# A decoder layer on one core: two weight loads moved ahead of a phase boundary, weight splits and one VectorE order moved with them, and one expert's load freed of a wait

**Profile.** One profiled execution on the slowest core, in us unless ns is written; L12 is line 12 of the kernel. 1 busy time (PEld: TensorE's weight loads), 2 busy tenths in 40 slices (PEclk: granted clock), 3 DMA queues, 4 the chain that ended last, 5 costly groups with the idle time before them and its releaser, 6 DMA issues. The chain is left out here.

```text
span 1492.8 us, 21043 instructions
## 1 busy us (share of the span) xinstructions
PE 1380.6 (92%) x8471; PEld 984.4 (66%) x8471; DVE 581.7 (39%) x1302; ACT 560.3 (38%) x1065; POOL 102.1 (7%) x131
## 2 busy tenths in 40 slices
PE   6999999999999999999999999999986888788877
PEld 5888887787888887666667888855543444444432
DVE  6455565432531154656677556311111011101117
ACT  6524355222322146444552355433322222223223
POOL 0000000000000000000000011211111111111100
PEclk9999999999999999999999999999999899989999
DMA  6111111112234333112137754899999999999998
GB/s 185 43 29 43 29 29 43 30 32 72 84 99 114 107 86 130 57 36 71 36 121 230 266 191 164 312 414 416 415 416 417 416 416 416 416 416 416 416 404 340
DMA packets 130432, 312.52 MB, mean 209 GB/s; under 512 B 31120, under 2 KB 77200, under 8 KB 113184
## 3 DMA queue, kind: packets, MB, share of 16 engines
q1 hardware_dynamic: 118304, 285.96, 51.3%
q0 software_dynamic: 12032, 25.22, 4.4%
HBM read 283.81 MB, written 41.98 MB: 218 GB/s over the span
## 5 line engine op out<-in xcount | busy, mean ns | idle before, releaser
L2362 PE MATMUL ps<-r,m_xT 128*64 128x256 f32 x2048 | 256.2, 407 | 64.7 <-DMA r<-in_w 63.4
L130 PE MATMUL ps<-uTh,h_wh 128*128 128x512 f32 (+3 forms) x696 | 263.8, 379 | 4.4 <-DVE uTl L566 2.4
L131 PE MATMUL ps<-uTl,h_wh 128*128 128x512 f32 (+3 forms) x696 | 256.0, 368 | 0.0
L132 PE MATMUL ps<-uTh,h_wl 128*128 128x512 f32 (+3 forms) x696 | 255.8, 367 | 0.0
L2362 PEld LDWEIGHTS ps<-r,m_xT 128*64 128x64 f32 x2048 | 151.4, 146 | 152.0 <-DMA r<-in_w 71.9
L130 PEld LDWEIGHTS ps<-uTh,h_wh 128*128 128x128 f32 (+1 forms) x696 | 129.4, 186 | 28.7 <-DVE uTl L566 4.3
L2282 DVE TENSOR_TENSOR m_prod<-m_sig,ps 128x128 f32<-128x128 f32 x64 | 18.4, 288 | 332.8 <-ACT m_sig L2253 332.8
L132 PEld LDWEIGHTS ps<-uTh,h_wl 128*128 128x128 f32 (+1 forms) x696 | 129.4, 186 | 20.1
L131 PEld LDWEIGHTS ps<-uTl,h_wh 128*128 128x128 f32 (+1 forms) x696 | 129.6, 186 | 19.4 <-issue 0.2
L2346 PE MATMUL ps<-r,m_hT 128*64 128x512 f32 x512 | 122.4, 598 | 1.3 <-DVE m_hT L2286 0.9
L2243 ACT ACTIVATE m_y<-ps,gate 64x512 f32<-64x512 f32 x128 | 87.4, 683 | 80.0 <-PE ps L2346 78.4
(11 more groups left out here) (360 smaller groups left out, 2097.9 us busy)
## 6 DMA issues: line engine op xcount, KB each, us to landing
r<-in_w SPq DMA_DIRECT2D x190, 1024.0 KB, 24.1
h_w<-in_w_in SPq DMA_DIRECT2D x37, 512.0 KB, 4.2
gates<-h_sg POOLq DMA_DIRECT2D x16, 512.0 KB, 2.9
r<-y_moe SPq DMA_DIRECT2D x8, 1024.0 KB, 17.7
br_gate<-gates SPq DMA_DIRECT2D x14, 512.0 KB, 4.9
e_wo<-in_w_out SPq DMA_DIRECT2D x4, 1024.0 KB, 6.8
f_x<-in_x SPq DMA_DIRECT2D x8, 512.0 KB, 4.9
h_mid<-f_x SPq DMA_DIRECT2D x8, 512.0 KB, 4.4
```

The source lines that it names most:

```text
L130: pe.matmul(out, lh, rh, start=start, stop=False)
L131: pe.matmul(out, lh, rl, start=False, stop=False)
L132: return pe.matmul(out, ll, rh, start=False, stop=stop)
L2362: ins = pe.matmul(bank(UP_BANK + e % 2, 0, DE, CAP * f, CAP * (f + 1)).rearrange("p (r f) -> p r f", r=2), xT[i % 2][:, j, CAP * k:CAP * ( ...
```

**Starting point.**

- time, median of 3: 1494.65 us (1493.65 to 1495.77)
- profiled execution: time: 1494.65 us
- profiled execution: span: 1492.8 us
- TensorE busy: 1380.6 us (92%)
- VectorE busy: 581.7 us (39%)
- ScalarE busy: 560.3 us (38%)
- granted TensorE clock, mean: 0.98
- HBM traffic: 218 GB/s over the span

**Reference program.**

```python
def reference(x, meta_tokens, ...):          # x (1, 1024, 1024) float32, 16 meta tokens put ahead
    u = rmsnorm(h); proj = u @ w_in          # MLA latents, HGRN2 inputs, two gates
    o_mla = mla_branch(...)                  # 8 heads, causal attention, 128-query blocks
    o_hg = hgrn2_branch(...)
    merged = gate_m * (o_mla @ w_br_mla) + gate_h * (o_hg @ w_br_hgrn)
    h = h + merged @ w_out
    h = h + hier_moe(rmsnorm(h), ...)        # top-1 of 8 groups, top-2 of its 8 experts; 64 experts
    return rmsnorm(h)[:, N_META:]
```

**Modification.**

- `w_br_mla` tiles 2 and 3 (`load_w(DK + 2)`, `load_w(DK + 3)`) are loaded at the end of the first phase instead of the start of the second. Each waits for the split of the tile that held its buffer (8 and 9), and SyncE waits for both to land before it leaves the phase.
- The split of tile 8 moves from the last step (k = 31) to step k = 29 on ScalarE and VectorE; that of tile 9 stays in the last step.
- In VectorE's stream at step k = 30, the exception for the last step goes: the multiplication for half 0 now comes ahead of the maximum for half 1, as in every other step.
- The load of the stored products into `M` is cut from two transfers of 1.5 MB into twelve of 256 KB.
- In the second phase the weights of expert 6 (3 MB) no longer wait for the landing of the first row gather (`g.x_in[0]`).

```diff
@@ attention_part, sync
+            sp.wait_ge(wl_ok, DK + 1)
+            load_w(DK + 2)
             sp.wait_ge(f_mm, 2 * DK)
             for b in range(2):
                 sp.wait_ge(stored[b], 16 * (DK // 2 - 1))
-            for q in range(2):
-                sp.dma_start(g.M[q][:, 2:DK, :], g.gates[D + 2 * P:2 * D, q * 512:(q + 1) * 512].rearrange("(n p) t -> p n t", p=P)
-                             ).then_inc(m_in, 16)
+            for n in range(2, DK):
+                for q in range(2):
+                    sp.dma_start(g.M[q][:, n, :], g.gates[D + n * P:D + (n + 1) * P, q * 512:(q + 1) * 512]).then_inc(m_in, 16)
+            sp.wait_ge(wl_ok, DK + 2)
+            load_w(DK + 3)
             sp.wait_ge(m_gate_in, 32)
             sp.wait_ge(late_gate_in, 32)
-            sp.wait_ge(m_in, 32)
+            sp.wait_ge(m_in, 32 * (DK - 2))
             for b in range(2):
-                sp.wait_ge(w_in[b], 16 * (DK // 2 + 1))
+                sp.wait_ge(w_in[b], 16 * (DK // 2 + 2))
@@ attention_part, scalar
-                if i % 4 == 1 and 5 <= k < len(steps) - 3:
+                if i % 4 == 1 and k >= 5:
                     split_high(act, (k + 3) // 4)
                 elif k == len(steps) - 1:
-                    split_high(act, DK)
                     split_high(act, DK + 1)
@@ attention_part, vector
-                if k + 2 == len(steps):
-
-                    peak(k + 1, 1)
-                    normed(k + 1, 0)
-                    normed(k + 1, 1)
-                elif more:
+                if more:
                     normed(k + 1, 0)
                     peak(k + 1, 1)
                     normed(k + 1, 1)
...
-                if i % 4 == 1 and 5 <= k < len(steps) - 3:
+                if i % 4 == 1 and k >= 5:
                     split((k + 3) // 4)
                 elif k == len(steps) - 1:
-                    split(DK)
                     split(DK + 1)
@@ merge_part, sync
         def load_w(n):
-            if n >= 4:
-                sp.wait_ge(wl_ok, n - 3)
+            sp.wait_ge(wl_ok, n - 3)
...
         load_out(0)
-        load_w(2)
-        load_w(3)
         load_out(1)
@@ merge_part, scalar
         def high(n):
             act.wait_ge(mm_ok, done(n - 2, 1))
-            act.wait_ge(w_in[n % 2], 16 * (n // 2))
+            if n >= 4:
+                act.wait_ge(w_in[n % 2], 16 * (n // 2 - 1))
@@ output_part, sync
             store_h(TT - 1)
-
-            sp.wait_ge(g.x_in[0], 16)
             g.load_up(sp, 6, 6)
             g.load_down(sp, 6, 6)
```

**Effect.** Run time went up by 0.58%.

| | before | after |
|---|---|---|
| time, median | 1494.65 us (1493.65 to 1495.97) | 1503.21 us (1501.85 to 1505.22) |
| ratio to before, 95% interval | | 1.0058 (1.0047 to 1.0070) |
| span of the profiled execution | 1492.8 us | 1502.5 us |
| TensorE busy | 1380.6 us | 1383.1 us |
| HBM traffic over the span | 218 GB/s | 217 GB/s |

The kernel became slower by 8.6 us, 0.58%. The work is the same (312.52 MB are moved in both); what changed is when it happens.

What follows compares the result with a forecast made beforehand. The prediction took the work behind the boundary as bound by TensorE, then by the experts' transfers, passing the shift on: 1.3 + 0.5 + 2.1 = plus 3.9 us, with expert 6's load at zero. It forecast 1498.4 us, range 1495.6 to 1501.0.

Steps and rivals of the forecast that it cites:

- The early load of expert 6: Ahead of the first expert: filling a transfer hole and delaying the first gathers were counted as zero together.
- filled hole: Ahead of the experts: transfers busy only 0.35 of 2 us, about 1.3 us idle, which expert 6's load would fill.
- a later gather: First gathers share queues with 3 MB more, and the next expert's load waits for them through TensorE; no separate size.
- Tile 3's load: Phase boundary: issued close to 783.5 us, lands near 787.3, so SyncE arrives last, by about 2.1 us.
- VectorE's order: Attention step 30: half 1's maximum starts near 776.6 instead of 775.31 us, plus 1.3 us for everything behind it.
- 0.5 us for tile 8's split: Attention step 29: the split puts 0.69 us on VectorE ahead of the last step's maxima, 0.5 us counted.
- The forecast of 3.9 us for the start of the merge: Phase boundary: sum of 1.3 us (order), 0.5 us (split) and 2.1 us (SyncE last to arrive).
- Having tiles 2 and 3 early: Merge: its matmuls hardly wait for weights, so early tiles should give it almost nothing.
- the shift was passed on: Behind the boundary: work is bound by TensorE, then the experts' transfers, so the plus 3.9 us shift carries through.

**Why the prediction went the right way and stopped short.**

The prediction was 1498.4 us with 1501.0 as its upper end; measured were 1503.2 us, 8.6 us above the kernel before instead of 3.7 to 3.9. About half of the 8.6 us comes from the freed load of expert 6's weights, which the prediction counted as zero, and this is the step that failed: with that wait put back and all else kept, the kernel took 1499.1 us, 0.7 us above the forecast. The other half, 4.3 us, is lost at the phase boundary. There the size was nearly right, but more than the one late arrival of the forecast stands behind it.

**The early load of expert 6: forecast zero, measured about 4 us.** I weighed 1.3 us of filled hole against a later gather and called them even. With the wait put back and the rest of the change kept the kernel ran in 1499.1 instead of 1503.2 us; in the kernel before, taking the wait away alone cost 2.5 us. The trace shows why. The row gather that the first expert needs was issued with 3 MB more queued, and took 8.9 instead of 5.1 us to land. Before, TensorE's fillers (matmuls whose results nobody uses, with which it bridges the wait for the gather) ended at 963.66 us, about 2.2 us after the gather had landed (956.33 + 5.1 = 961.4), so nothing was waited for; after, they ended at 966.47 and TensorE idled 3.32 us. Part of that idle time comes from the fillers: before, some of them ran at half clock and they took 8.83 us, after they took 7.36 us and so covered 1.5 us less. By these traces it is one reason, not tested by itself, why the same line cost less in the kernel before, where the fillers took 8.96 us and TensorE idled 1.55 us. The next expert's weights can only be asked for when the first expert frees its buffer, so the transfers saved at 960 us turned into a hole at 974 to 978, and there every microsecond counts, because from there the kernel is bound by transfers. The Trainium skill, "DMA: Bandwidth & Descriptors", section "Queues, rings and completion order", states that each transfer engine takes turns between the queues that it has work for, packet by packet; the 3.8 us that the gather lost with more work in the queue beside it agree with this.

**At the boundary the prediction left out the transfers into M, the stored products that the second phase needs.** The change puts "wait for tile 8's split, then load tile 2" into SyncE's stream ahead of the transfers into M, and cuts these from two into twelve. In the profile they start at 773.0 us instead of 768.7, and the last lands near 785.8 instead of 779.8, behind VectorE's end (784.2), while all engines must meet before the next phase. With only that part of the change in the kernel (tile 2's load and the split of tile 8 early, twelve transfers into M) the time was 1498.65 us, 4.1 us above the kernel before; with the whole change except that expert 6's load kept its wait it was 4.3 us above. The prediction's sum has no term for M at all; none was needed in the kernel before, where M landed 3.7 us ahead of VectorE's end, but the new order of issue used that slack up. How much of the 6 us comes from the later start (4.3 us) and how much from twelve transfers instead of two was not tried separately.

**Tile 3's load: right in size, but not alone.** I said that it would land near 787.3 us, 2.1 us behind VectorE's last work. It landed near 786.6, 2.4 us behind, and was the last to arrive in the changed kernel's trace. But with tile 3 loaded behind the boundary again the kernel was still 3.9 us above the one before (4.3 with it early). In the trace of that kernel the last transfer into M landed at 786.60 us, and VectorE's last work ended at 786.98, because TensorE's clock had fallen during the attention's last product (3.26 us instead of 1.97). So in an execution where the clock falls there, three arrivals lie within about a microsecond, and taking one away gives little. Whether tile 3's load alone would hold the boundary, with M early, was not tried.

**VectorE's order and the split: the delay was right, its price was not.** I forecast 1.3 us for the order and 0.5 us for tile 8's split, and added 2.1 us for SyncE. As arithmetic this is the latest arrival, 787.3 less 783.46. In the trace of the changed kernel the last transposes start 1.5 us later against the attention's step 29, near the 1.8 forecast, and the order alone, with nothing late in SyncE's stream, cost 2.1 us of time. But with the old order put back beside the early loads the time stayed at 4.1 us above: VectorE arrived as early as before and TensorE idled 6.85 us. A meeting of all engines takes the latest arrival, and the late transfers set that without the new order. The forecast of 3.9 us for the start of the merge came out at 4.14 partly by luck, since M, which was left out, would have held it nearly as long.

**The clock fell to its half level in two places, which the prediction had nowhere.** Behind 5.09 us of idling at the boundary and behind 3.32 us ahead of the first expert the granted clock was 0.50, the level of 1.2 GHz. In the trace it made the first nine matmuls of the merge take 3.98 us instead of 2.16 (the first thirteen 5.01 instead of 3.07, 1.94 us more), and the first expert 2.0 us longer. Its price in time is smaller and not settled: with fillers that kept the clock up at the boundary the kernel ran in 1499.15 us against 1499.11 without, since the merge then waited for its split weights and the fillers did not shorten the delay; with more fillers ahead of the first expert the changed kernel ran in 1502.1 against 1503.2 us, within the intervals. The Trainium skill, "TensorE: Matmul & The Clock Gate", Part 1, states that the clock's level is set by how busy the engine has been recently, and that the number of slow matmuls differs between runs of one kernel. The traces agree: three kernels whose code is the same up to the end of the merge (the changed one, the one with expert 6's wait put back, the one with more fillers ahead of the first expert) had 9, 13 and 8 slow matmuls near the merge's start, and the attention's last product took 1.97, 2.90 and 3.68 us in them.

**What held.** Having tiles 2 and 3 early should give almost nothing, I wrote: from its start to the output stage the merge took 45.62 us after the change and 44.57 before, and less the 1.94 us of slow clock that is 0.9 us saved, little more than the 0.5 us by which two traces of the same merge code differ. And the shift was passed on: 9.78 us at the first buffer release became 10.5 us at the end of the span, both counted from the same matmul of step 29, and in the other nine kernels the two shifts differ by at most 1.4 us.

**What to carry to other kernels.**

Where engines meet at a barrier, list the arrival of each, the transfer queue with every transfer that it waits for included, and price a change by the latest of them: moving a load into such a phase moves all that is issued behind it, and a wait ahead of it moves it further. A free stretch of the transfer engines is no gain to fill if something small that sits on the critical path, such as a first gather, is about to be issued: the bulk transfer here raised its landing time from 5.1 to 8.9 us, and later transfers wait for what the gather feeds. Where several arrivals lie close together, putting one back gains little (3.9 instead of 4.3 us here), so test each with the others out of the way. When one wait is taken away for a gain, ask which engine it was protecting.

**What the runs showed of the hardware.**

- A gather of 512 KB took 4.4 to 7.4 us to land in the eight kernels where the next 3 MB waited for it (5.1 us in the kernel before), 0.3 to 0.6 us behind the last transfer queued ahead of them; in the three kernels that queued the 3 MB at once it took 8.8 to 8.9 us, 3.3 to 3.4 us behind that transfer.
- The same idle stretch does not always lower the clock. With VectorE's new order TensorE idled 2.6 us ahead of the last transposes: in three traces the granted clock fell to 0.50 during that stretch or within 0.7 us of its end, in the changed kernel's trace only at 785.8, in the next idle stretch. The 2.45 us at the barrier left it at 1.00 in the kernel before; where 2.37 us of idling stood 3.4 us ahead of them it was 0.56 over the 3 us behind.
- Keeping the clock up with fillers need not pay: at the boundary no matmul was slow any more, and the time stayed at 1499.15 us against 1499.11 (intervals of 1.5 to 1.9 us to either side).
- Between the last arrival at the barrier and TensorE's next matmul lay 1.6 us where VectorE arrived last (783.46 to 785.04) and 1.8 us where SyncE did (786.62 to 788.41).
- Twelve transfers of 256 KB into M took from 773.0 to about 785.8 us, two of 1.5 MB from 768.7 to about 779.8.
